# An MLP on the unscaled input: the norm's factor moved behind the two products

## The chip, the cores and the metric

One core of one Trainium2 chip runs the kernel. The metric is the device time of one execution in microseconds (us); lower is better. The kernel before takes 3491.68 us (median of 3 executions, 3488.53 to 3492.76).

## What is computed

The reference is a model of two blocks with 256 tokens and 1024 channels. The change touches only the last step of each of the two layers of the second block:

```
def second_block(...):
    h = x
    for i in range(DEPTH):          # DEPTH = 2
        ...
        h = h + memory_cross_attention(rmsnorm_2(h, ln_x[i]), ...)
        hn = rmsnorm_2(h, ln_mlp[i])
        h = h + jnp.square(jax.nn.relu(hn @ mlp_w1[i])) @ mlp_w2[i]
```

`rmsnorm_2(h, w)` is h times w (by channel) times s (by token), with s = 1/sqrt(mean(h*h) + 1e-6) over the 1024 channels. `mlp_w1` is 1024 x 4096, `mlp_w2` 4096 x 1024. Since s is positive and one number for each token, relu(s a) squared is s*s times relu(a) squared, and s*s = 1/(mean + eps).

## The kernel before

**Layout.** Activations lie with channels on the 128 partitions: `x` is the residual stream, eight chunks (DC = 8) of 128 channels by 256 tokens, in fp32. A *pair* is two chunks, 128 x 512. The four pairs are the four *banks* in which a product with 1024 outputs leaves PSUM.

**Products in three passes.** A product of weight w and input x is made from splits: `high` is the value rounded to fp32r (a ScalarE, ACT, copy) and `low` the rest (a VectorE, DVE, subtraction). PE adds w_high x_high, w_high x_low and w_low x_high. Weights come through a ring of three slots, each used as two *pieces*. A piece is split by `split_high` (line 427, ACT) and `split_low` (line 439, DVE) and takes 48 matmuls of 256 columns on PE (lines 372 to 374 in `split_steps`, or lines 1830 to 1832 for the first piece of a product whose input arrives pair by pair). `split_high` of piece p waits until PE is done with piece p-2. Each engine runs its own written-out list of instructions in order; semaphores tie them together.

**Around the change.** `cross_*` ends with the product `x_o` (four pieces), whose four banks are added to x by `residual_bank` on DVE (line 631). Then, in `mlp_*` (lines 3138 to 3188):

1. ACT squares each pair of x into `z.sq` as its bank arrives (`block_norm_act`, line 545, the squares at line 552), and splits the first piece of `mlp1` before the last pair.
2. PE sums the squares over the channels with eight fp32 products against ones (`block_norm_pe`, line 536, products at line 541). The profile has two rows for each fp32 product.
3. ACT makes s from the sum with Ln and Exp (`roots_act`, lines 522 and 525).
4. DVE makes h = x * w * s, one chunk at a time (line 588), ACT takes its high part (line 453), DVE its low part (line 594), pair by pair (`norm_split_dve`, line 582). PE starts `mlp1` when the first pair is split.
5. `mlp1` is 16 pieces. Its outputs pass through ACT (Relu at line 3159, Square at 3164, Copy to fp32r at 3166) and DVE (line 3181), one bank for each piece.
6. `mlp2` is 16 pieces, four for each output bank, and `residual_bank` adds each bank to x (line 633). `x_complete` (line 637) is a one-element copy that signals the end of it.

In layer 0 two small steps of the next layer's filter net run beside pieces 28 to 31 (`net_pe`, `net_act`, `net_dve`: products at line 2403, Sin at line 2411, DVE steps at lines 2417 to 2423 and 960 to 976). Layer 1 then starts with `filter_*`: ACT squares x (line 2466), PE sums the squares (line 541). After layer 1 the output is written by one DMA (line 3299).

Of the kernel before, what the change touches and what calls it, by code (L numbers as in the profile page):

```python
# [13 lines left out]
F32 = mybir.dt.float32  # L14
# [3 lines left out]
ALU = mybir.AluOpType  # L18
ACT = mybir.ActivationFunctionType
AX = mybir.AxisListType.X  # L20

P = 128
# [116 lines left out]
def two_blocks(nc, a, upto=99):  # L139
    ctx = ExitStack()  # L140
    with ctx:
# [275 lines left out]
        def split_linear(*what, between=None, **how):  # L417
            for p in split_steps(*what, **how):
                if between:
                    between(p)  # L420
# [115 lines left out]
        def block_norm_pe(sq):  # L536
            b = acquire("act")
            for c in range(DC):
                if c % 2 == 0:
                    TE.wait_ge(S["squares"], S.nth(TE, "squares"))  # L540
                m = mm(ps[:, b, 0:T], C["ones"], sq[:, c, :], start=(c == 0), stop=(c == DC - 1))  # L541
            m.then_inc(S["tile_for_act"], 1)
            frees(b, "roots")
# [87 lines left out]
        def residual_bank(b):  # L631

            VE.tensor_tensor(x[:, 2 * b:2 * b + 2, :], take("dve").rearrange("p (c n) -> p c n", c=2),
                x[:, 2 * b:2 * b + 2, :], ALU.add).then_inc(S["residual_in"], 1)
            VE.wait_ge(S["residual_in"], S.nth(VE, "residual_in"))

        def x_complete(name="x_new"):
            VE.tensor_copy(small[:, 1:2], small[:, 0:1]).then_inc(S[name], 1)
            VE.wait_ge(S[name], S.nth(VE, name))
# [1655 lines left out]
        def second_places():  # L2295
# [72 lines left out]
            back(after_norm)  # L2368
            z.act_high, z.act_low = parts(r.split(D_FF // P * T)), parts(r.split(D_FF // P * T))
            z.h_high = parts(uvr_r[:, 4096:4096 + DC * T])  # L2370
            z.relu = [parts(uvr[:, 6144 + i * 512:6144 + (i + 1) * 512]) for i in range(2)]
            z.act = [parts(uvr[:, 7168 + i * 512:7168 + (i + 1) * 512]) for i in range(2)]
            return z

        def rewind(r, to):
# [718 lines left out]
        def cross_dve(L):  # L3094
            z = z2

            def head_norm(dst, gain, name):
                norm_dve()
                for k in range(2):
                    d = dst.rearrange("p (i k) n -> p k i n", k=2)[:, k]  # L3100
                    signal = name if k else "dve_step"
                    VE.scalar_tensor_tensor(out=d, in0=d, scalar=V[gain][:, 2 * L + k:2 * L + k + 1],
                        in1=z.rs, op0=ALU.mult, op1=ALU.mult).then_inc(S[signal], 1)
                    VE.wait_ge(S[signal], S.nth(VE, signal))
            split_low()
            split_low()
            for b in range(4):
                residual_bank(b)
                split_low()
            x_complete()  # L3110
            split_low()
            block_norm_dve(z.rs, V["ln_x"][:, 8 * L:8 * L + 8], name="h_part")
            split_low()
            split_x_dve(h, h_low, z.h_high)
            split_low()
            head_norm(z.xk, "x_kn", "xk_ready")
            for _ in range(5):
                split_low()
            split_low()
            head_norm(z.xq, "x_qn", "xq_ready")  # L3120
            split_low()

            def out(i):
                VE.tensor_copy(h[:, 2 * i:2 * i + 2, :],
                    take("dve").rearrange("p (c n) -> p c n", c=2)).then_inc(S["o_out"], 1)
                VE.wait_ge(S["o_out"], S.nth(VE, "o_out"))
            attention_dve(4, z.xp, None, 256 ** -0.5, z.xst, out)
            split_x_dve(h, h_low, z.h_high)
            for b in range(4):
                if b < 2:  # L3130
                    split_low()
                residual_bank(b)
            x_complete()

        NF = D_FF // P // 2
        NET_BESIDE = (12, 14)

        def mlp_pe(L):
            z = z2
            block_norm_pe(z.sq)  # L3140
            split_linear("mlp1", z.h_high, h_low, DC, D_FF, "act", "relu_out", first="x_split")
            out = split_steps("mlp2", z.act_high, z.act_low, D_FF // P, D, "dve", "residual_in", first="act_split")
            for n, _ in enumerate(out):
                if L < DEPTH - 1 and n in NET_BESIDE:
                    net_pe(L + 1, NET_BESIDE.index(n))

        def mlp_act(L):
            z = z2
            block_norm_act(z.sq, z.rs, "residual_in", split_high)
            split_x_act(h, z.h_high, "h_part")  # L3150
            split_high()
            for p in range(2, 2 * NF + 2):
                if p < 2 * NF:
                    split_high()
                if L < DEPTH - 1 and p - 2 - NF in NET_BESIDE:
                    net_act(L + 1, NET_BESIDE.index(p - 2 - NF))
                if p - 2 < NF:
                    i = p - 2
                    SE.activation(z.relu[i % 2], take("act").rearrange("p (c n) -> p c n", c=2),
                        ACT.Relu).then_inc(S["relu_out"], 1)  # L3160
                    SE.wait_ge(S["relu_out"], S.nth(SE, "relu_out"))
                    if i >= 2:
                        SE.wait_ge(S["act_split"], NF * L + i - 1)
                    SE.activation(z.act[i % 2], z.relu[i % 2], ACT.Square).then_inc(S["act_step"], 1)
                    SE.wait_ge(S["act_step"], S.nth(SE, "act_step"))
                    SE.activation(z.act_high[:, 2 * i:2 * i + 2, :], z.act[i % 2], ACT.Copy).then_inc(S["act_high"],
                        1)
                    SE.wait_ge(S["act_high"], S.nth(SE, "act_high"))

        def mlp_dve(L):  # L3170
            z = z2
            split_low()
            norm_split_dve(z.rs, V["ln_mlp"][:, 8 * L:8 * L + 8], h_low, z.h_high)
            split_low()
            for p in range(2, 2 * NF + 3):
                if p < 2 * NF:
                    split_low()
                if p - 2 < NF:
                    i = p - 2
                    VE.wait_ge(S["act_high"], S.nth(VE, "act_high"))  # L3180
                    VE.tensor_tensor(z.act_low[:, 2 * i:2 * i + 2, :], z.act[i % 2],
                                     z.act_high[:, 2 * i:2 * i + 2, :].bitcast(F32), ALU.subtract)\
                        .then_inc(S["act_split"], 1)
                elif p - NF >= 6 and (p - NF) % 4 == 2:
                    residual_bank((p - NF) // 4 - 1)
                if L < DEPTH - 1 and p - 2 - NF in NET_BESIDE:
                    net_dve(L + 1, NET_BESIDE.index(p - 2 - NF))
            x_complete()
# [168 lines left out]
```

## Time and profile before

| what | value |
|---|---|
| median of 3 executions | 3491.68 us |
| the profiled execution's own time | 3490.48 us |
| its span in the trace | 3488.7 us |
| PE busy | 3348.3 us (96%) |
| DVE busy | 2120.4 us (61%) |
| ACT busy | 1776.2 us (51%) |
| mean granted TensorE clock | 0.98 of full |

The span runs from the first to the last instruction; the execution's own time is 1.8 us longer. PE is the TensorE matmul, PEld its weight load, which overlaps it. In a row of the timeline a matmul's duration is longer than the distance to the next one, because matmuls are pipelined: the starts tell the rate. `[3.55 <-X]` at the end of a row is the idle time of that engine before the row, and what ended it. L541 is line 541.

### The profile page before, as it was taken

To read this page: it belongs to the slowest core of one execution; us is meant where nothing else is said; L and a number is where in the kernel's file an instruction comes from. 1 tells how busy PE (TensorE), PEld (TensorE's weight loads), DVE (VectorE), ACT (ScalarE), POOL (GpSimd) and SP (SyncE) were. 2 spreads that over 40 slices of the span, in tenths; PEclk is the share of its full clock that TensorE was granted. 3 is DMA by queue.
4 is the path that set the end of the run, shared out by engine and by line. 5 is a ranking of instruction groups with operands and counts; after the bars stand their busy time and mean duration, and the time that the engine had idled before them with its cause. 6 is when DMAs were issued, how large, how long until landed. Compare 5 with 4: busy or idle time off the path is not lost.

```text
span 3488.7 us, 56333 instructions
## 1 busy us (share of the span) xinstructions
PE 3348.3 (96%) x23414; PEld 3098.7 (89%) x23414; DVE 2120.4 (61%) x3180; ACT 1776.2 (51%) x2702; POOL 636.5 (18%) x260
## 2 busy tenths in 40 slices
PE   6889999999999889999999999999999999999899
PEld 6879999998888779999988887979989988899899
DVE  7654956657777556946655665565645456755543
ACT  4524556664444545566655554455446444545462
POOL 0000886650000004976620000000000000000000
PEclk8979999999999999999999999999999999999999
DMA  7433554448887424544456663433435633244355
GB/s 251 133 133 115 170 180 141 140 158 286 272 275 245 147 79 153 181 158 139 140 194 194 198 194 122 148 109 122 169 133 169 176 115 121 88 158 159 108 181 133
DMA packets 263697, 565.59 MB, mean 162 GB/s; under 512 B 15438, under 2 KB 93714, under 8 KB 262674
## 3 DMA queue, kind: packets, MB, share of 16 engines
q1 hardware_dynamic: 263444, 561.99, 49.0%
q8 instruction: 187, 3.06, 0.4%
q14 instruction: 66, 0.54, 0.1%
HBM read 560.89 MB, written 1.05 MB: 161 GB/s over the span
## 4 chain that ended last, share of the span: by engine, by line
PE 84%; DVE 7%; ACT 3%; DMA 3%; POOL 2%; issue 1%; SPq 0%; DVEq 0%; ACTq 0%
PE ps L372 9%; PE ps L374 9%; PE ps L373 9%; PE ps L1830 7%; PE ps L1831 7%; PE ps L1832 7%; PE ps L1912 6%; PE ps L1914 6%; PE ps L1913 6%; PE ps L1878 3%; POOL uvr_split L2230 2%; DVE ring_split L445 2%; PE ps L502 1%; PE ps L728 1%; PE ps L541 1%
## 5 line engine op out<-in xcount | busy, mean ns | idle before, releaser
L2230 POOL TENSOR_TENSOR uvr_split<-uvr,high_split 128x1024 fp32r<-128x1024 f32 x172 | 432.0, 2515 | 1060.5 <-ACT high_split L1959 1060.5
L1832 PE MATMUL ps<-consts_sb_split,uvr_split 128*128 128x256 f32 x2048 | 579.1, 283 | 0.0
L1959 ACT ACTIVATE high_split<-uvr 128x1024 fp32r<-128x1024 f32 x342 | 360.9, 1056 | 236.5 <-PE ps L1914 172.5
L374 PE MATMUL ps<-uvr_split,ring_split 128*128 128x256 f32 x1680 | 478.6, 285 | 0.0
L1831 PE MATMUL ps<-ht_split,high_split 128*128 128x256 f32 x1488 | 423.7, 285 | 0.0
L445 DVE TENSOR_TENSOR ring_split<-big,high_split 128x2048 fp32r<-128x2048 f32 x111 | 251.8, 2268 | 267.3 <-ACT high_split L437 266.2
L445 DVE TENSOR_TENSOR ring_split<-big,hot_split 128x2048 fp32r<-128x2048 f32 (+2 forms) x111 | 248.6, 2240 | 268.3 <-ACT hot_split L437 266.9
L1830 PE MATMUL ps<-consts_sb_split,high_split 128*128 128x256 f32 x1392 | 402.9, 289 | 6.8 <-DVE ht_split L577 3.8
L1913 PE MATMUL ps<-uvr_split,hot_split 128*128 128x512 f32 x1024 | 398.5, 389 | 0.0
L1832 PEld LDWEIGHTS ps<-consts_sb_split,uvr_split 128*128 128x128 f32 x2048 | 392.0, 191 | 0.0
L488 ACT ACTIVATE big<-ps 128x512 f32<-128x512 f32 (+1 forms) x226 | 132.3, 586 | 404.1 <-PE ps L374 240.5
L374 PEld LDWEIGHTS ps<-uvr_split,ring_split 128*128 128x128 f32 x1680 | 325.0, 193 | 0.0
L374 PE MATMUL ps<-rest_split,ring_split 128*128 128x256 f32 x1048 | 295.5, 282 | 0.0
L1831 PEld LDWEIGHTS ps<-ht_split,high_split 128*128 128x128 f32 x1488 | 288.5, 194 | 0.1
L373 PE MATMUL ps<-ht_split,high_split 128*128 128x256 f32 (+1 forms) x1000 | 284.6, 285 | 0.0
L437 ACT ACTIVATE hot_split<-big 128x2048 fp32r<-128x2048 f32 (+2 forms) x111 | 207.8, 1872 | 149.2 <-PE ps L374 118.5
L437 ACT ACTIVATE high_split<-big 128x2048 fp32r<-128x2048 f32 x111 | 210.3, 1895 | 143.7 <-PE ps L374 121.4
L373 PE MATMUL ps<-ht_split,hot_split 128*128 128x256 f32 x992 | 282.3, 285 | 0.0
L2143 DVE TENSOR_TENSOR uvr_split<-uvr,high_split 128x1024 fp32r<-128x1024 f32 x170 | 208.2, 1225 | 119.3 <-ACT high_split L1959 117.3
L1830 PEld LDWEIGHTS ps<-consts_sb_split,high_split 128*128 128x128 f32 x1392 | 267.2, 192 | 9.2 <-issue 4.2
L1912 PE MATMUL ps<-high_split,hot_split 128*128 128x512 f32 x680 | 265.7, 391 | 1.7 <-DVE hot_split L2146 1.6
L1914 PE MATMUL ps<-high_split,hot_split 128*128 128x512 f32 x680 | 264.7, 389 | 0.0
(449 smaller groups left out, 8640.0 us busy)
## 6 DMA issues: line engine op xcount, KB each, us to landing
uvr<-peer_uv SPq DMA_DIRECT2D x512, 512.0 KB, 3.8
big<-mlp_w SPq DMA_DIRECT2D x32, 2048.0 KB
big<-w_in SPq DMA_DIRECT2D x26, 2048.0 KB
uvr<-mod_w SPq DMA_DIRECT2D x56, 512.0 KB, 6.8
big<-peer_w_q SPq DMA_DIRECT2D x8, 2048.0 KB
big<-hy_w_in SPq DMA_DIRECT2D x6, 2048.0 KB
big<-mod_w SPq DMA_DIRECT2D x24, 512.0 KB, 3.9
big<-mod_w SPq DMA_DIRECT2D x8, 1024.0 KB
```

The source lines that it names most:

```text
L373: mm(out, wh, x_low[:, k, :], start=False, stop=False)
L374: m = mm(out, wl, x_high[:, k, :], start=False, stop=en)
L437: SE.activation(high_part(p, w), w, ACT.Copy).then_inc(S["w_high"], 1)
L445: VE.tensor_tensor(piece(p, ring_r), w, high_part(p, w).bitcast(F32), ALU.subtract)\
L1830: mm(out, w_high, x_high, start=start, stop=False, **kw)
L1831: mm(out, w_high, x_low, start=False, stop=False, **kw)
L1832: return mm(out, w_low, x_high, start=False, stop=stop, **kw)
L1912: mm(out, p_high[:, tok], expert_high(e)[:, f], start=False, stop=False, skip_group_check=True)
L1913: mm(out, p_high[:, tok], expert_low(e)[:, f], start=False, stop=False, skip_group_check=True)
L1914: m = mm(out, p_low[:, tok], expert_high(e)[:, f], start=False, stop=False, skip_group_check=True)
L1959: SE.activation(expert_high(e), expert(e), ACT.Copy).then_inc(S["expert_high"], 1)
L2230: GE.tensor_tensor(expert_low(j), expert(j), expert_high(j).bitcast(F32), ALU.subtract)\
```

## The change

The MLP's input is no longer normalised. ACT multiplies each chunk of x by the norm's weight and rounds it (`mlp_high`), DVE makes `mlp_low` = x * w - high in one instruction. Both are done per residual pair, inside the loop over the banks of `x_o` (`scaled_low` is called for pairs 0 and 1 after bank 1, then after banks 2 and 3). The squares are taken after the whole of x is there, into `h`; PE sums them after the second piece of `mlp1`. ACT evicts mean + eps with one Identity (before `split_high` of piece 4), DVE takes its reciprocal (before `split_low` of piece 8), and each output bank of `mlp2` is multiplied by it in PSUM before it is added to x (`scaled_residual_bank`). Ln and Exp of this norm, the products x * w * s, and the wait of `mlp1` on them are gone. Two buffers move: `mlp_high` lies where `relu` and `act` lay, and these lie where `h_high` lay.

```diff
+            z.mlp_high, z.mlp_low = parts(uvr_r[:, 6144:8192]), split_at_(0, DC * T)
+            z.relu = [parts(uvr[:, 4096 + i * 512:4096 + (i + 1) * 512]) for i in range(2)]
+            z.act = [parts(uvr[:, 5120 + i * 512:5120 + (i + 1) * 512]) for i in range(2)]
+            z.rs2 = z.rs6[:, 0:1, :]
...
                 residual_bank(b)
+                for c in ((), (0, 1), (2,), (3,))[b]:
+                    scaled_low(L, c)
             x_complete()
 
+        def scaled_low(L, c):
+            gain = V["ln_mlp"][:, 8 * L:8 * L + 8]
+            VE.wait_ge(S["x_high"], S.nth(VE, "x_high", 2))
+            for k in (2 * c, 2 * c + 1):
+                m = VE.scalar_tensor_tensor(out=z2.mlp_low[:, k, :], in0=x[:, k, :], scalar=gain[:, k:k + 1],
+                    in1=z2.mlp_high[:, k, :].bitcast(F32), op0=ALU.mult, op1=ALU.subtract)
+            m.then_inc(S["x_split"], 1)
+
+        def scaled_residual_bank(b):
+            t, dst = take("dve").rearrange("p (c n) -> p c n", c=2), x[:, 2 * b:2 * b + 2, :]
+            VE.tensor_tensor(t, t, z2.rs2.to_broadcast([P, 2, T]), ALU.mult).then_inc(S["dve_step"], 1)
+            VE.wait_ge(S["dve_step"], S.nth(VE, "dve_step"))
+            VE.tensor_tensor(dst, t, dst, ALU.add).then_inc(S["residual_in"], 1)
+            VE.wait_ge(S["residual_in"], S.nth(VE, "residual_in"))
...
         def mlp_pe(L):
-            block_norm_pe(z.sq)
-            split_linear("mlp1", z.h_high, h_low, DC, D_FF, "act", "relu_out", first="x_split")
+            first = split_steps("mlp1", z.mlp_high, z.mlp_low, DC, D_FF, "act", "relu_out", first="x_split")
+            for n, _ in enumerate(first):
+                if n == 1:
+                    block_norm_pe(h)
+                    mean_in[L] = expected["roots"]
...
         def mlp_act(L):
-            block_norm_act(z.sq, z.rs, "residual_in", split_high)
-            split_x_act(h, z.h_high, "h_part")
+            gain = V["ln_mlp"][:, 8 * L:8 * L + 8]
+            for c in range(0, DC, 2):
+                if c == DC - 2:
+                    split_high()
+                SE.wait_ge(S["residual_in"], S.nth(SE, "residual_in"))
+                for k in (c, c + 1):
+                    SE.activation(z.mlp_high[:, k, :], x[:, k, :], ACT.Copy, scale=gain[:, k:k + 1])\
+                        .then_inc(S["x_high"], 1)
+            SE.wait_ge(S["x_new"], S.nth(SE, "x_new"))
+            for c in range(0, DC, 2):
+                SE.activation(h[:, c:c + 2, :], x[:, c:c + 2, :], ACT.Square).then_inc(S["squares"], 1)
+                SE.wait_ge(S["squares"], S.nth(SE, "squares"))
             split_high()
             for p in range(2, 2 * NF + 2):
+                if p == 4:
+                    SE.activation(z.rs2[:, 0, :], take("act")[:, 0:T], ACT.Identity, scale=1.0 / D, bias=eps_col)\
+                        .then_inc(S["roots"], 1)
...
         def mlp_dve(L):
             split_low()
-            norm_split_dve(z.rs, V["ln_mlp"][:, 8 * L:8 * L + 8], h_low, z.h_high)
             split_low()
             for p in range(2, 2 * NF + 3):
+                if p == 8:
+                    VE.wait_ge(S["roots"], mean_in[L])
+                    VE.reciprocal(z.rs2, z.rs2).then_inc(S["dve_step"], 1)
...
-                    residual_bank((p - NF) // 4 - 1)
+                    scaled_residual_bank((p - NF) // 4 - 1)
```

What this does to the order of the instructions is best seen on two engines. First DVE, from the last pieces of `x_o` to the first of `mlp1`, before (`xt` is x, `ring_split` a weight's low part, `ht` is h, `uvr_split` its high part):

```order
L633 TENSOR_TENSOR xt<-ps,xt 128x512 x3
L638 COPY small<-small 128x1
L445 TENSOR_TENSOR ring_split<-big,high_split 128x8x256
L588 SCALAR_TENSOR_TENSOR ht<-xt,vecs_sb,big 128x256 x4
L594 TENSOR_TENSOR ht_split<-ht,uvr_split 128x512
L588 SCALAR_TENSOR_TENSOR ht<-xt,vecs_sb,big 128x256 x2
L594 TENSOR_TENSOR ht_split<-ht,uvr_split 128x512
L588 SCALAR_TENSOR_TENSOR ht<-xt,vecs_sb,big 128x256 x2
L594 TENSOR_TENSOR ht_split<-ht,uvr_split 128x512 x2
L445 TENSOR_TENSOR ring_split<-big,hot_split 128x8x256
```

and in the changed kernel, from bank 1 on (`rest_split` is `mlp_low`):

```order
L633 TENSOR_TENSOR xt<-ps,xt 128x512
L3143 SCALAR_TENSOR_TENSOR rest_split<-xt,vecs_sb,uvr_split 128x256 x4
L633 TENSOR_TENSOR xt<-ps,xt 128x512
L3143 SCALAR_TENSOR_TENSOR rest_split<-xt,vecs_sb,uvr_split 128x256 x2
L633 TENSOR_TENSOR xt<-ps,xt 128x512
L3143 SCALAR_TENSOR_TENSOR rest_split<-xt,vecs_sb,uvr_split 128x256 x2
L638 COPY small<-small 128x1
L445 TENSOR_TENSOR ring_split<-big,high_split 128x8x256
L445 TENSOR_TENSOR ring_split<-big,hot_split 128x8x256
```

The split of the input now stands ahead of the split of the first weight piece (L445), and the norm's eight products x * w * s are gone.

Second PE, the sum of the squares in layer 1, before:

```order
L374 MATMUL ps<-uvr_split,ring_split 128x256
L541 MATMUL ps<-big,consts_sb 128x256 x8
L1830 MATMUL ps<-uvr_split,hot_split 128x256
L1831 MATMUL ps<-ht_split,hot_split 128x256
L1832 MATMUL ps<-uvr_split,ring_split 128x256
```

and in the changed kernel, 96 matmuls (two pieces) after the start of `mlp1`:

```order
L373 MATMUL ps<-rest_split,high_split 128x256
L374 MATMUL ps<-uvr_split,ring_split 128x256
L541 MATMUL ps<-ht,consts_sb 128x256 x8
L372 MATMUL ps<-uvr_split,hot_split 128x256
L373 MATMUL ps<-rest_split,hot_split 128x256
```

The eight products stood between the last matmul of `x_o` and the first of `mlp1`; now they stand between matmuls of `mlp1`.

## Rows read from the trace of the kernel before

**Rows 1.** The profile's page: busy time of each engine.

```profile
PE 3348.3 (96%) x23414; PEld 3098.7 (89%) x23414; DVE 2120.4 (61%) x3180; ACT 1776.2 (51%) x2702; POOL 636.5 (18%) x260
```

**Rows 2.** Timeline of PE, layer 0 (start, duration, engine, line, count, idle before).

```profile
2617.02 0.28 PE L374 MATMUL ps<-uvr_split,ring_split 128*128 128x256 f32 x1
2617.14 3.62 PE L541 MATMUL ps<-big,consts_sb 128*128 128x256 f32 x16
2624.31 0.55 PE L1830 MATMUL ps<-uvr_split,high_split 128*128 128x256 f32 x1 [3.55 <-DVE ht_split L594]
```

**Rows 3.** Timeline of DVE, the same place.

```profile
2617.41 0.69 DVE L633 TENSOR_TENSOR xt<-ps,xt 128x512 f32<-128x512 f32 x1 [5.07 <-PE ps L374]
...
2618.32 2.29 DVE L445 TENSOR_TENSOR ring_split<-big,high_split 128x2048 fp32r<-128x2048 f32 x1
...
2624.08 0.88 DVE L588 SCALAR_TENSOR_TENSOR ht<-xt,vecs_sb,big 128x256 f32<-128x256 f32 x2
```

**Rows 4.** Timeline of ACT, the same place.

```profile
2618.13 0.63 ACT L552 ACTIVATE big<-xt 128x512 f32<-128x512 f32 x1 [3.12 <-DVE xt L633]
2620.88 0.47 ACT L522 ACTIVATE big<-ps,small 128x256 f32<-128x256 f32 x1 [2.11 <-PE ps L541]
...
2626.92 1.90 ACT L437 ACTIVATE hot_split<-big 128x2048 fp32r<-128x2048 f32 x1
```

**Rows 5.** Timeline of ACT in block one: instructions with a column of numbers as operand.

```profile
290.36 1.30 ACT L562 ACTIVATE consts_sb_split<-ht,modv 128x256 fp32r<-128x256 f32 x3 [0.61 <-DVE ht L570]
```

**Rows 6.** Timeline of ACT and DVE in the steady part of mlp1.

```profile
2643.42 1.92 ACT L437 ACTIVATE high_split<-big 128x2048 fp32r<-128x2048 f32 x1 [2.04 <-PE ps L374]
```

```profile
2645.37 2.29 DVE L445 TENSOR_TENSOR ring_split<-big,high_split 128x2048 fp32r<-128x2048 f32 x1 [2.87 <-ACT high_split L437]
```

**Rows 7.** Groups of DVE instructions: reciprocals, a fill in PSUM (busy, mean ns, idle before).

```profile
L694 DVE RECIPROCAL big<-big 128x2 f32<-128x2 f32 x36 | 5.9, 164 | 29.1 <-ACT big L676 28.6 <-DVE small L2861 0.3
...
L2138 DVE MEMSET ps<- 128x512 f32 x8 | 3.9, 485 | 1.5 <-DVE ps L2138 1.1 <-DVE big L2118 0.4
...
L2092 DVE RECIPROCAL uvr<-uvr 128x8 f32<-128x8 f32 x4 | 0.8, 203 | 0.1
```

**Rows 8.** Timelines of DVE, ACT and PE near the end of layer 0's mlp2.

```profile
2797.31 0.68 DVE L633 TENSOR_TENSOR xt<-ps,xt 128x512 f32<-128x512 f32 x1
...
2803.76 2.29 DVE L445 TENSOR_TENSOR ring_split<-big,hot_split 128x2048 fp32r<-128x2048 f32 x1 [2.50 <-ACT hot_split L437]
```

```profile
2801.30 0.42 ACT L2411 ACTIVATE uvr<-uvr 64x256 f32<-64x256 f32 x1 [4.93 <-DVE uvr L976]
```

```profile
2806.11 0.39 PE L372 MATMUL ps<-rest_split,hot_split 128*128 128x256 f32 x1 [0.20 <-DVE ring_split L445]
```

**Rows 9.** Timelines of DVE, ACT and PE where layer 1 begins.

```profile
2812.24 0.69 DVE L633 TENSOR_TENSOR xt<-ps,xt 128x512 f32<-128x512 f32 x1 [3.37 <-PE ps L374]
```

```profile
2814.48 2.62 ACT L2466 ACTIVATE big<-xt 128x512 f32<-128x512 f32 x4
```

```profile
2815.41 3.62 PE L541 MATMUL ps<-big,consts_sb 128*128 128x256 f32 x16
```

**Rows 10.** Timeline of DVE at the end of layer 1.

```profile
3482.75 0.69 DVE L633 TENSOR_TENSOR xt<-ps,xt 128x512 f32<-128x512 f32 x1 [7.15 <-PE ps L374]
```

**Rows 11.** Stretches: length, busy time (count) by engine, granted clock, DMA share, GB/s.

```profile
2620.76:2624.31 3.55, 0.00 (x1) 0.03 (x1) 2.48 (x6) 2.15 (x4) 0.00 (x0) 0.99 0.99 378
2624.31:2627.65 3.34, 3.34 (x16) 3.34 (x16) 3.25 (x7) 1.90 (x3) 0.00 (x0) 0.50 0.00 1
2627.65:2640.00 12.35, 12.35 (x104) 12.35 (x104) 5.66 (x5) 7.17 (x7) 0.00 (x0) 1.00 0.10 30
...
3296.66:3300.00 3.34, 3.34 (x16) 3.34 (x17) 3.25 (x7) 1.90 (x3) 0.00 (x0) 0.51 0.00 1
...
1259.86:1261.26 1.40, 0.00 (x0) 0.03 (x1) 1.26 (x3) 0.76 (x2) 0.00 (x0) 0.50 0.00 0
1261.26:1265.70 4.44, 4.44 (x21) 4.44 (x22) 1.66 (x3) 0.00 (x0) 0.00 (x0) 0.50 0.00 0
```

More of the change, by code:

```diff
@@ L2370, in second_places @@
             z.h_high = parts(uvr_r[:, 4096:4096 + DC * T])
-            z.relu = [parts(uvr[:, 6144 + i * 512:6144 + (i + 1) * 512]) for i in range(2)]
-            z.act = [parts(uvr[:, 7168 + i * 512:7168 + (i + 1) * 512]) for i in range(2)]
+            z.mlp_high, z.mlp_low = parts(uvr_r[:, 6144:8192]), split_at_(0, DC * T)
+            z.relu = [parts(uvr[:, 4096 + i * 512:4096 + (i + 1) * 512]) for i in range(2)]
+            z.act = [parts(uvr[:, 5120 + i * 512:5120 + (i + 1) * 512]) for i in range(2)]
+            z.rs2 = z.rs6[:, 0:1, :]
             return z
@@ L3132, in cross_dve @@
                 residual_bank(b)
+                for c in ((), (0, 1), (2,), (3,))[b]:
+                    scaled_low(L, c)
             x_complete()
+        def scaled_low(L, c):
[11 more added lines that the diff above has]
+            VE.wait_ge(S["residual_in"], S.nth(VE, "residual_in"))
+        mean_in = {}
         NF = D_FF // P // 2
@@ L3148, in mlp_act @@
             z = z2
-            block_norm_act(z.sq, z.rs, "residual_in", split_high)
-            split_x_act(h, z.h_high, "h_part")
+            gain = V["ln_mlp"][:, 8 * L:8 * L + 8]
[10 more added lines that the diff above has]
+                SE.wait_ge(S["squares"], S.nth(SE, "squares"))
             split_high()
             for p in range(2, 2 * NF + 2):
+                if p == 4:
+                    SE.activation(z.rs2[:, 0, :], take("act")[:, 0:T], ACT.Identity, scale=1.0 / D, bias=eps_col)\
+                        .then_inc(S["roots"], 1)
+                    SE.wait_ge(S["roots"], S.nth(SE, "roots"))
                 if p < 2 * NF:
@@ L3172, in mlp_dve @@
             split_low()
-            norm_split_dve(z.rs, V["ln_mlp"][:, 8 * L:8 * L + 8], h_low, z.h_high)
             split_low()
             for p in range(2, 2 * NF + 3):
+                if p == 8:
+                    VE.wait_ge(S["roots"], mean_in[L])
+                    VE.reciprocal(z.rs2, z.rs2).then_inc(S["dve_step"], 1)
+                    VE.wait_ge(S["dve_step"], S.nth(VE, "dve_step"))
                 if p < 2 * NF:
```

## The prediction

> **What bounds the kernel now.** I read the page first: PE is busy for 3348.3 of 3488.7 us [rows 1], so time is gained only where PE stands still or runs slowly, and any matmul put between others of an unbroken row is paid in full. Then I read the timelines of PE, DVE and ACT where the MLP begins in layer 0; layer 1 repeats it to the hundredth, 672.35 us later. The reader should see one chain [rows 2 to 4]. The last matmul of `x_o` starts at 2617.02. Behind it PE sums the squares (16 rows of L541 from 2617.14, the sum ready for ACT at 2620.88), then stands still for 3.55 us while ACT makes s, DVE multiplies and both split the first pair. The first matmul of `mlp1` starts at 2624.31, that is 7.17 us after the sum of the squares began, 3.7 of it the sum itself. Third, the stretches [rows 11]: behind that idle time PE has half the granted clock (0.50, which is 1.2 GHz) for 3.34 us and 15 matmuls start in it, one each 0.21 to 0.22 us; from 2627.65 the clock is full and they start each 0.12 us. From there to the end of `mlp2` PE has one gap, of 0.20 us, near the end in layer 0 [rows 8].
>
> **The start of mlp1 (gain).** Banks 0 to 2 of `x_o` arrive well before the end, and their scaled splits fit beside its matmuls: DVE stands still for 5.07 us ahead of the last bank and ACT for 3.12 us [rows 3, 4]. What counts is the last bank. Its addition starts at 2617.41 and ends at 2618.10 [rows 3]. Then ACT scales two chunks. Three instructions of this size with a column operand take 1.30 us in a row [rows 5], two about 0.91: 2619.05. DVE follows with two instructions of the L588 kind, 0.88 us [rows 3]: with 0.05 to start, 2619.98. The one-element copy and its waits take 0.2 (the addition ends at 2618.10, the next split starts at 2618.32), then `split_low` of piece 0 takes 2.29 [rows 3]; its high part has been ready since before ACT's idle time of 3.12 us. That ends at 2622.45, and PE starts some 0.15 us later, at 2622.6. So the split of the weight, formerly hidden under the sum of the squares, is now the end of the chain. The gain is 2624.31 - 2622.6 = **1.7 us** a layer.
>
> **The sum of the squares (loss).** It is not removed, it is moved to where PE has no gap. Sixteen rows take 3.62 us of which the last row's own length is 0.38, so they start 0.216 apart and hold PE for 16 x 0.216 = **3.5 us** a layer [rows 2]. Nothing hides them: PE is the bound there, and their input, four squares of 0.63 us [rows 4] made from about 2620.2 to 2622.8, is ready ten microseconds early. Before, the same products hid the weight split; that is why moving them loses more than removing the rest of the norm gains.
>
> **Second piece.** ACT now splits piece 1 after the squares, at about 2622.8 instead of 2626.92 [rows 4], DVE ends at about 2627.1, and PE needs it near 2629.9. No cost.
>
> **Mean and reciprocal.** ACT's eviction of the mean (0.47, as L522 [rows 4]) falls ahead of `split_high` of piece 4, where ACT stands still for 2.04 us [rows 6]. The reciprocal of 128x256 has no row. Two columns take 0.164 us and eight take 0.203 [rows 7], so 0.0065 a column, and 256 columns extrapolate to 1.8 us; the lower bound is the 0.4 to 0.5 us of a plain instruction of that width. DVE's idle ahead of `split_low` is 2.87 us [rows 6] and the split itself ends at 2647.66, while PE, which finished a piece at 2643.4, finishes the next 48 x 0.12 = 5.76 later, at 2649.2: 1.5 us to spare. So at either end it costs nothing; it would have to exceed 4 us.
>
> **The output banks (loss).** Each bank gets one more 128x512 instruction on DVE, from PSUM to PSUM. The nearest is the addition, 0.69 [rows 10], with 0.03 to start: **0.7 us**. The ends are 0.5, a fill of the same size in PSUM (0.485 [rows 7]), and 0.9, two instructions of the L588 kind for as many elements [rows 3]. Five of the eight banks arrive while DVE has idle time before the next split. Three are felt. In layer 0, bank 2 stands ahead of the net's chain of small steps on DVE, ACT's Sin at 2801.30 waits for that chain's last step, the split of the last piece follows the Sin on ACT, and PE is already waiting 0.20 us for it [rows 8]: all of the 0.7 us comes through. The last bank of layer 0 lets ACT square x for layer 1, first at 2814.48, whose first square ends about 0.3 us before PE turns to the sum at 2815.41 [rows 9]; of 0.7 us about 0.4 to 0.5 remain: 0.5. The last bank of layer 1 ends the kernel [rows 10]: 0.7.
>
> **The clock.** PE would stand still from about 2617.3 to 2622.6, 5.3 us instead of 3.55. After 3.55 us it had half the clock for 3.34 us in both layers [rows 11], in which 15 matmuls took 1.5 us more than 15 x 0.12. I take the same loss after the longer idle, so a difference of 0. The ends are: no low clock at all, -1.5 us a layer; or the low stretch twice as long. +1.5 a layer; the trace has a stretch of nearly that length, 1.40 idle and then 4.44 busy microseconds at 0.50 [rows 11]. The Trainium skill, TensorE: Matmul & The Clock Gate, section HAM oscillation, speaks against the change here: it says long gaps send the array back to the low clock and advises to keep it fed. By that rule the products that filled the gap were worth something where they stood, and the sum would lie nearer its upper end; the trace agrees as far as that the clock is low behind the gap (0.50), and has no gap of 5.3 us before dense fp32r work.
>
> **The sum.** Layer 0: -1.7 + 3.5 + 0.7 + 0.5 = +3.0. Layer 1: -1.7 + 3.5 + 0.7 = +2.5. Together **+5.5 us**: 3490.5 + 5.5 = 3496.0 against the profiled execution's own time. The median shown is 1.2 above that execution, so the median becomes 3497.2.
>
> **Rivals.**
> *The low clock lasts twice as long* (the side of slower). For it: the idle time grows by half and nothing runs in it; the place in [rows 11]. Against: behind 3.55 us it was the same 3.34 us twice. It gives 5.5 + 2 x 1.5 = +8.5, 3500.2. It decides at 0.2% from the half of it on: +7.0 is reached when the low stretch is longer by some 1.7 us a layer.
> *The low clock falls away or shortens*. For it: the old sum ended just before its idle stretch, and a different position of the gap may be judged differently. Against: the gap is longer. It gives 5.5 - 3.0 = +2.5, 3494.2.
> *The sum of the squares costs less inside mlp1*, since PE may have hidden slack, or its weight (the same ones for all eight) is cheap. Then 2 x 3.5 goes: -1.5, 3490.2. Against: starts 0.12 apart without a gap in [rows 2, 11] leave no slack.
> *The change does not shorten the start*, because the early splits delay `residual_bank` or ACT. Against: the idle 5.07 and 3.12 us. It would give +8.9.
>
> **How the numbers follow.** About what a measurement of this kernel can tell from no change is 0.2%, or 7.0 us. The forecast has a chance of 0.60; its own spread of some 1.5 us puts a fifth of it beyond +7.0. The longer low clock has 0.16, the shorter 0.14, the cheap sum 0.05, the unshortened start 0.03; 0.02 stays for a fall of over 7 us, which no case here gives, as even all gains together make about -4.5. Slower: 0.12 + 0.13 + 0.03 = 0.28. Faster: 0.02. The rest, 0.70, is within 0.2%. The range goes from the shorter low clock less the 1.2 us between profiled execution and median, 3493.0, to the longer one with 1.8 us for the unknown prices, 3502.0.
>
> **What would show it.** In the profile of the changed kernel, layer 0: last matmul of `x_o` at 2617.0, first of `mlp1` at 2622.6, idle 5.3 released by L445 on DVE; 16 rows of L541 with no idle before, some 11.5 us plus the low clock's loss after that start; a stretch at 0.50 of about 3.4 us; a reciprocal near 1.8 us with no PE idle behind it; PE idle of 0.9 in place of 0.20 at the last piece of layer 0; two DVE rows of 0.7 at each bank, the last ending the kernel. I am wrong if the gap ends by another releaser, if PE has gaps in `mlp1`, or if the low stretches differ from 3.3 us.

## The result

The changed kernel takes 3496.95 us (median of 20 executions, 3491.19 to 3502.59) against 3490.61 us for the kernel before on the same chip (20 executions, 3484.35 to 3492.94): ratio 1.0021, 95% interval 1.0015 to 1.0027. In a second comparison it was 1.0022 (1.0011 to 1.0033), where 1.0018 had been expected. By the medians it is 6.3 us slower, by the ratio, which is not the quotient of the two medians, 7.3 us. The interval goes from 5.2 to 9.4 us, so the 0.2% (7.0 us) that the prediction took as its limit lies inside it. Forecast were 3497.2 us and +5.5 us.

The profiled execution has a span of 3494.3 us, 5.6 more than that of before [rows 1].

```profile
span 3494.3 us, 56331 instructions
PE 3350.0 (96%) x23414; PEld 3100.5 (89%) x23414; DVE 2124.8 (61%) x3182; ACT 1777.8 (51%) x2708; POOL 637.0 (18%) x260
```

The place where the MLP begins, layer 0, in the timelines of PE, DVE and ACT:

```profile
2613.54 0.28 PE L374 MATMUL ps<-uvr_split,ring_split 128*128 128x256 f32 x1
2618.91 0.58 PE L1830 MATMUL ps<-uvr_split,high_split 128*128 128x256 f32 x1 [5.10 <-DVE ring_split L445]
```

```profile
2613.86 0.69 DVE L633 TENSOR_TENSOR xt<-ps,xt 128x512 f32<-128x512 f32 x1 [2.15 <-PE ps L374]
2615.59 0.88 DVE L3143 SCALAR_TENSOR_TENSOR rest_split<-xt,vecs_sb,uvr_split 128x256 fp32r<-128x256 f32 x2 [1.04 <-ACT uvr_split L3179]
2616.39 0.15 DVE L638 COPY small<-small 128x1 f32<-128x1 f32 x1
2616.57 2.29 DVE L445 TENSOR_TENSOR ring_split<-big,high_split 128x2048 fp32r<-128x2048 f32 x1
```

```profile
2614.58 0.91 ACT L3179 ACTIVATE uvr_split<-xt,vecs_sb 128x256 fp32r<-128x256 f32 x2 [2.06 <-DVE xt L633]
2616.57 2.62 ACT L3183 ACTIVATE ht<-xt 128x512 f32<-128x512 f32 x4 [1.08 <-DVE small L638]
2619.22 1.91 ACT L437 ACTIVATE hot_split<-big 128x2048 fp32r<-128x2048 f32 x1
```

This is the forecast chain: last addition, two scalings on ACT (0.91), two splits on DVE (0.88), the one-element copy, and then the 2.29 us of the weight split L445, which the trace names as what ended PE's idle time. From the last matmul of `x_o` to the first of `mlp1` it is now 5.37 us; in [rows 2] it was 7.29. PE now stands still for 5.10 us in one piece, where in [rows 2] it stood still for 3.55.

Two pieces later comes the sum of the squares (timeline of PE):

```profile
2632.37 0.28 PE L374 MATMUL ps<-uvr_split,ring_split 128*128 128x256 f32 x1
2632.49 3.62 PE L541 MATMUL ps<-ht,consts_sb 128*128 128x256 f32 x16
2635.76 0.47 PE L372 MATMUL ps<-uvr_split,high_split 128*128 128x256 f32 x1
2636.06 0.28 PE L373 MATMUL ps<-rest_split,high_split 128*128 128x256 f32 x1
```

It starts without idle time, its 16 rows are those of [rows 2], and the next piece starts 3.27 us later (with 0.30 instead of 0.12 to its second matmul). 3.27 + 0.18 = 3.45 us a layer, in a row of matmuls that has no gap.

The stretches behind the idle time, layer 0 and layer 1 (columns as in [rows 11]):

```profile
2613.82:2618.91 5.09, 0.00 (x0) 0.00 (x0) 3.93 (x5) 3.15 (x6) 0.00 (x0) 0.77 0.79 276
2618.91:2623.37 4.46, 4.46 (x21) 4.46 (x22) 2.21 (x1) 2.19 (x2) 0.00 (x0) 0.50 0.40 156
...
3297.24:3302.62 5.38, 5.38 (x25) 5.38 (x26) 2.29 (x1) 2.17 (x2) 0.00 (x0) 0.50 0.35 133
```

The granted clock fell while PE was still idle (0.77 is the mean of that stretch), and then 4.46 and 5.38 us of matmuls ran at 0.50, where it was 3.34 in both layers before. With its part in the idle time the low stretch is 6.83 us long in both layers:

```profile
2616.54:2623.37 6.83, 4.46 (x21) 4.46 (x22) 4.50 (x2) 4.43 (x5) 0.00 (x0) 0.50 0.62 237
...
3295.79:3302.62 6.83, 5.38 (x25) 5.39 (x26) 3.69 (x2) 3.56 (x4) 0.00 (x0) 0.50 0.49 185
```

The reciprocal, near the middle of `mlp1` (timeline of DVE):

```profile
2664.01 1.75 DVE L3215 RECIPROCAL big<-big 128x256 f32<-128x256 f32 x1
2667.03 2.29 DVE L445 TENSOR_TENSOR ring_split<-big,high_split 128x2048 fp32r<-128x2048 f32 x1 [1.27 <-ACT high_split L437]
```

1.75 us, and DVE is still idle for 1.27 us behind it: no cost. The ends of the layers, in the timelines of PE and DVE (against [rows 8 to 10]):

```profile
2805.39 0.39 PE L372 MATMUL ps<-rest_split,hot_split 128*128 128x256 f32 x1 [0.93 <-DVE ring_split L445]
...
2815.27 3.69 PE L541 MATMUL ps<-big,consts_sb 128*128 128x256 f32 x16 [0.42 <-ACT big L2468]
```

```profile
3487.65 0.70 DVE L3150 TENSOR_TENSOR ps<-ps,big 128x512 f32<-128x512 f32 x1 [7.14 <-PE ps L374]
3488.38 0.69 DVE L3152 TENSOR_TENSOR xt<-ps,xt 128x512 f32<-128x512 f32 x1
```

PE waits 0.93 us instead of 0.20 for the last piece of layer 0, and 0.42 us for the first square of layer 1; the multiplication (0.70) stands ahead of the last addition.

**Where the time went.** I take each MLP as a stage from the start of the last matmul of `x_o` to the start of the last of `mlp2` (before, layer 0: 2617.02 to 2811.85). Microseconds from the two traces:

| part | before | changed | difference |
|---|---|---|---|
| start to the last matmul of x_o, layer 0 | 2617.02 | 2613.54 | -3.48 |
| MLP stage, layer 0 | 194.83 | 197.59 | +2.76 |
| layer 1 up to the last matmul of x_o | 477.52 | 480.73 | +3.21 |
| MLP stage, layer 1 | 193.06 | 195.47 | +2.41 |
| last matmul to the end | 6.26 | 7.00 | +0.74 |
| span | 3488.69 | 3494.33 | +5.64 |

The first and third rows hold, but for the 0.42 us, instructions that the change does not touch. What the change itself does is 2.76 + 0.42 + 2.41 + 0.74 = **+6.3 us**. The rest of those two rows is looked at with the second run of the kernel before and with the run of both edits.

### The profile page after: what moved, and what is told of

Read it like the earlier page. It is cut to its first block, busy times and chain, and to the rows that moved or that the text cites. A ratio compares the mean times of both kernels' runs of the same rounds, so it can differ in the third digit from the quotient of the medians.

```text
span 3494.3 us, 56331 instructions
## 1 busy us (share of the span) xinstructions
PE 3350.0 (96%) x23414; PEld 3100.5 (89%) x23414; DVE 2124.8 (61%) x3182; ACT 1777.8 (51%) x2708; POOL 637.0 (18%) x260
## 4 chain that ended last, share of the span: by engine, by line
PE 84%; DVE 7%; ACT 3%; DMA 2%; POOL 2%; issue 1%; DVEq 0%; SPq 0%; ACTq 0%
PE ps L372 9%; PE ps L374 9%; PE ps L373 9%; PE ps L1830 7%; PE ps L1831 7%; PE ps L1832 7%; PE ps L1912 7%; PE ps L1914 6%; PE ps L1913 6%; PE ps L1878 3%; DVE ring_split L445 2%; POOL uvr_split L2230 2%; PE ps L541 1%; PE ps L502 1%; DMA big<-mod_w 1%
## 5 line engine op out<-in xcount | busy, mean ns | idle before, releaser
L445 DVE TENSOR_TENSOR ring_split<-big,high_split 128x2048 fp32r<-128x2048 f32 x111 | 251.8, 2269 | 270.7 <-ACT high_split L437 270.1
L445 DVE TENSOR_TENSOR ring_split<-big,hot_split 128x2048 fp32r<-128x2048 f32 (+2 forms) x111 | 248.7, 2240 | 271.6 <-ACT hot_split L437 270.8
L372 PE MATMUL ps<-uvr_split,high_split 128*128 128x256 f32 (+1 forms) x840 | 242.4, 289 | 8.1 <-DVE ring_split L445 5.0
L372 PE MATMUL ps<-uvr_split,hot_split 128*128 128x256 f32 (+1 forms) x840 | 242.3, 288 | 4.9 <-DVE ring_split L445 4.0
```

The source lines that it names most:

```text
L372: mm(out, wh, x_high[:, k, :], start=st, stop=False)
L445: VE.tensor_tensor(piece(p, ring_r), w, high_part(p, w).bitcast(F32), ALU.subtract)\
```

## The experiments

Theory: the change pays 3.5 us a layer for products that formerly ran while PE had nothing else to do, pays again in clock for the emptier gap, and gains only 1.9 because a weight split takes the place of the norm as the end of the chain. Main rival: the scaled banks or the weight split cost it, wherever the sum stands. Each median is compared with the kernel before on the same chip. The changed kernel itself was run again on the chip of the first three experiments (3497.91 us); on the other chips its ratio has to stand in for it. Since executions of one kernel spread over some 10 us, I read the two MLP stages of each trace as well; they repeat to 0.1 us, but for the low clock in them.

**The sum of the squares back in the gap.**

```diff
-            for n, _ in enumerate(first):
-                if n == 1:
-                    block_norm_pe(h)
-                    mean_in[L] = expected["roots"]
+            block_norm_pe(z.sqm)
+            mean_in[L] = expected["roots"]
+            for _ in first:
+                pass
...
                     SE.activation(z.mlp_high[:, k, :], x[:, k, :], ACT.Copy, scale=gain[:, k:k + 1])\
                         .then_inc(S["x_high"], 1)
+                SE.activation(z.sqm[:, c:c + 2, :], x[:, c:c + 2, :], ACT.Square).then_inc(S["squares"], 1)
+                SE.wait_ge(S["squares"], S.nth(SE, "squares"))
             SE.wait_ge(S["x_new"], S.nth(SE, "x_new"))
-            for c in range(0, DC, 2):
-                SE.activation(h[:, c:c + 2, :], x[:, c:c + 2, :], ACT.Square).then_inc(S["squares"], 1)
-                SE.wait_ge(S["squares"], S.nth(SE, "squares"))
```

(The Identity that evicts the mean moves ahead of piece 1 with it.)

> The changed kernel, but the squares are taken pair by pair as the banks arrive (into a place of their own) and PE sums them between x_o and mlp1, as before the change; the scaled split of x and the scaled banks stay. My theory: the loss of the change is the sum of the squares standing inside mlp1 (3.5 us a layer) and the low clock behind a gap of 5.1 us (about 2 us a layer). With the sum in the gap, PE stands still for only 1.8 us ahead of mlp1, which still starts 5.4 us after the last matmul of x_o; no low clock. Against the changed kernel -7.0 - 4.0 = -11, so about 4.7 us faster than the kernel before (0.9987). Rival: the sum costs the same wherever it stands and the loss comes from the scaled banks and the weight split; then within 1 us of the changed kernel (1.002). If only the clock theory is wrong: -7, about 1 us faster than before.

Measured: 3484.28 us, ratio 0.9982 (0.9973 to 0.9991), 5.0 us under before and 13.6 under the changed kernel on the same chip. Timeline of PE, and the stretch behind its gap:

```profile
2616.00 3.62 PE L541 MATMUL ps<-big,consts_sb 128*128 128x256 f32 x16
2621.26 0.39 PE L1830 MATMUL ps<-uvr_split,high_split 128*128 128x256 f32 x1 [1.64 <-DVE ring_split L445]
```

```profile
2621.30:2626.00 4.70, 4.70 (x39) 4.70 (x40) 2.29 (x1) 0.86 (x1) 0.00 (x0) 1.00 0.38 146
```

The start of `mlp1` is where it was, 5.38 us after `x_o`, the same wait ends the gap, but the sum is in it and the clock behind it is 1.00. The stages are 192.17 and 189.67 us: 5.4 and 5.8 less than in the changed kernel, 11.2 together, as the theory had it. The scaled banks and the weight split at the end of the gap are still there, so the rival falls. The idea of the change is sound; where it puts the sum loses the time.

**The first weight piece split early.**

```diff
                 residual_bank(b)
+                if b == 2:
+                    split_low()
...
             for c in range(0, DC, 2):
-                if c == DC - 2:
+                if c == DC - 4:
                     split_high()
```

(and `mlp_dve` begins with one `split_low` less.)

> The changed kernel, but the first weight piece of mlp1 is split before the last bank of x_o is added (split_high ahead of bank 2 on ACT, split_low behind bank 2 on DVE). The sum of the squares stays inside mlp1. My theory: split_low of 2.29 us is the end of the chain that starts mlp1, so the gap on PE falls from 5.1 to 2.8 us and is ended by DVE's scaled split: -4.6 us against the changed kernel, plus 0 to -3 by a shorter low clock; so 0 to +2 us against the kernel before (1.0000 to 1.0006). Rival: another wait ends the gap (the last bank's own chain through ACT takes longer); then the time is that of the changed kernel.

Measured: 3491.74 us, ratio 1.0005 (0.9996 to 1.0014), inside what was expected of the ratio, but by a mechanism that neither side had. Timeline of PE:

```profile
2614.83 0.28 PE L374 MATMUL ps<-uvr_split,ring_split 128*128 128x256 f32 x1
2614.95 0.28 PE L1830 MATMUL ps<-uvr_split,high_split 128*128 128x256 f32 x1
...
2624.88 0.40 PE L372 MATMUL ps<-uvr_split,hot_split 128*128 128x256 f32 x1 [4.01 <-DVE ring_split L445]
```

and of ACT:

```profile
2615.88 0.91 ACT L3181 ACTIVATE uvr_split<-xt,vecs_sb 128x256 fp32r<-128x256 f32 x2 [3.71 <-DVE xt L633]
2617.87 2.62 ACT L3185 ACTIVATE ht<-xt 128x512 f32<-128x512 f32 x4 [1.08 <-DVE small L638]
2620.52 1.91 ACT L437 ACTIVATE hot_split<-big 128x2048 fp32r<-128x2048 f32 x1
```

With its weight ready, `mlp1` starts 0.12 us after `x_o`, without any idle time, on the three pairs that have been split already, and the fourth is there when it gets to it. Then it runs into piece 1 and waits 4.01 us, since ACT, in its fixed order, makes the four squares (2.62 us) ahead of that piece's split. So the split of piece 0 was indeed what held the start, more so than thought, and the next thing late is the split of piece 1. Stages: 196.03 and 194.13 us, 1.6 and 1.3 less than in the changed kernel. That is 2.9 together where at least 4.6 was expected; the rest of the 6.2 us by which the median fell does not stand in the stages.

**Both.** The two edits together.

> Both edits at once: the sum of the squares back in the gap, and the first weight piece split early. My theory: PE goes from x_o to the sum and from there to mlp1 almost without idle time; mlp1 starts 3.7 us after the last matmul of x_o instead of 5.4 (7.3 before the change); no low clock. Against the changed kernel 2 x (1.7 + 3.5 + 2.0) = -14.4, so 8 us faster than before (0.9977). Rival: the gains do not add, since the sum of the squares is then itself the end of the chain and the last square on ACT is late: -11 against the changed kernel as in the run with the sum in front alone.

Measured: 3484.95 us, ratio 0.9982 (0.9971 to 0.9993): 4.3 us under before, where 8 were expected; the stages, though, are 190.29 and 187.77 us, 4.5 and 5.3 less than before and 7.3 and 7.7 less than in the changed kernel, as expected. Timeline of PE:

```profile
2623.47 3.62 PE L541 MATMUL ps<-big,consts_sb 128*128 128x256 f32 x16
2626.74 0.47 PE L1830 MATMUL ps<-uvr_split,high_split 128*128 128x256 f32 x1
```

PE goes from `x_o` through the sum into `mlp1` without a gap. The missing microseconds lie ahead of layer 0's MLP: its last matmul of `x_o` stands at 2623.35. The same program was run again.

> The version with both edits once more. In the first profile its two MLP stages were 4.5 and 5.3 us shorter than before, but the last matmul of x_o in layer 0, ahead of which no instruction differs, came at 2623.4 instead of 2617.0, with 123 us of low clock before it instead of 106. My theory: that part of the kernel is drawn anew in each execution and has nothing to do with the edit; then this run shows another value of it, and the same 190.3 and 187.8 us for the two stages. Median 8 us under before. Rival: the edit makes the build slow at the start for a reason of its own; then x_o ends again near 2623 and the median stays 4 us under before.

Measured: 3480.26 us, 0.9985 (0.9976 to 0.9994), 6.5 us under before. The stages are 190.28 and 187.77 again, and that matmul stands at 2611.15. The position is drawn anew in each execution; the edit does not set it. Over the fourteen traces of this study that matmul stands between 2608.6 and 2623.4 us, with 96 to 126 us of low clock ahead of it, mostly later where there is more. This is also the likely source of the table's first row (102 us of low clock ahead of it in the changed kernel, 106 before). The median lies between the two theories' values.

**The kernel before against itself.**

> The kernel before against itself: 1.000, and its second profile shows how far the stages without any change differ between two executions. My theory: the MLP stages are 194.8 and 193.1 us again, and layer 1 ahead of its MLP takes 477.5 us again or differs by its low-clock stretches alone.

Measured: 1.0005 (0.9996 to 1.0014). The first stage is 194.83 again. The second is 194.25 instead of 193.06, and layer 1 ahead of it takes 475.58 instead of 477.52, with nothing changed. What differs is the low clock: behind the same gap of 3.55 us in layer 1, 6.2 us of `mlp1` ran at half clock and not 3.4; and further on in layer 1 a place that had half clock in the first trace, behind a gap of 2.84 us, had none in the second. The same place in before (upper) and in the changed kernel (lower):

```profile
2989.50:2992.90 3.40, 3.40 (x9) 2.69 (x8) 3.37 (x3) 0.00 (x0) 0.00 (x0) 0.50 1.04 397
```

```profile
2989.50:2995.40 5.90, 5.90 (x14) 4.73 (x15) 5.68 (x7) 1.09 (x1) 0.00 (x0) 0.50 0.97 355
```

Unchanged code, and a low stretch of another length behind the same gap. From the start behind that gap to the next one this costs 1.24 us (16.53 against 17.77). An earlier place in layer 1 does the same, again before (upper) and changed (lower):

```profile
2839.31:2842.72 3.41, 3.41 (x18) 3.41 (x18) 2.41 (x6) 0.00 (x0) 0.00 (x0) 0.50 0.00 0
```

```profile
2838.41:2845.24 6.83, 6.83 (x33) 6.83 (x33) 2.86 (x6) 0.35 (x1) 0.00 (x0) 0.50 0.00 0
```

From the end of layer 0's MLP to the next gap behind this place it is 2.08 us more (55.42 against 53.34), of which 0.42 is the wait for the first square. The two places and the 0.42 make up the table's third row (+3.21) to 0.1 us. Over the fourteen traces that stretch of the program takes 475.3 to 483.8 us, rising with the low clock in it (6.8 to 20.5 us). In both traces of the changed kernel it took 480.7 us, and 475.3 to 483.8 in those of its variants; whether the change draws it towards long low stretches or luck did, these runs do not settle.

**The gap filled.**

```diff
+            b = acquire("act")
+            acquired["act"] -= 1
+            for _ in range(11):
+                mm(ps[:, b, 0:T], C["ones"], consts[:, 0:T], start=True, stop=True)
             for n, _ in enumerate(first):
```

> The changed kernel with 11 fp32 products (22 rows, 4.75 us) that compute nothing of use, put on PE right behind x_o, into a bank that mlp1 overwrites. They fill the gap of 5.1 us and end before mlp1 can start. My theory of the clock: the low clock comes from the idle gap; filled, it is gone, and the 20 matmuls at half rate cost nothing more: -2.0 us a layer, -4 against the changed kernel (about +2.3 against before). Rival: the low clock has nothing to do with the idle gap, or its loss is hidden later: same time as the changed kernel, or up to 1 us slower for the extra products.

Measured: 3494.53 us, ratio 1.0015 (1.0006 to 1.0024); the changed kernel's 1.0021 is within that interval, so the median alone does not tell. The trace does:

```profile
2613.35 4.91 PE L3165 MATMUL ps<-consts_sb 128*128 128x256 f32 x22
2618.61 0.39 PE L1830 MATMUL ps<-uvr_split,high_split 128*128 128x256 f32 x1 [0.35 <-DVE ring_split L445]
```

```profile
2618.60:2622.00 3.40, 3.39 (x28) 3.40 (x29) 1.15 (x1) 2.19 (x2) 0.00 (x0) 1.00 0.53 207
```

`mlp1` starts at the same distance, 5.38 us, but at full clock: stages 195.65 and 193.11 us, 1.9 and 2.4 less than in the changed kernel, with 22 useless rows more. So the low clock does come from the idle gap. All traces together say the same: each of the eight starts of `mlp1` behind a gap of 5.1 us (four traces, two layers) had low clock, so had the four behind 3.55 us, and none of the fourteen behind 1.64 us or less (seven traces) had any. The sum of the squares ahead of `mlp1`, when it leaves a short gap as in the run with the sum in front, is therefore worth more than its own time. The Trainium skill, TensorE: Matmul & The Clock Gate, section HAM oscillation, tells of matmuls that start at the low clock behind each wait for data, and advises to restructure the loop so that PE stays warm; these rows agree (0.50 behind the idle 5.10 us, 1.00 behind the filled gap). Layer 1 drew 20.5 us of low clock ahead of its MLP in this trace, which took back 3.0 of the 4.3 us.

**One product of eight.** The other seven chunks' squares are left out of the mean.

```diff
-                    block_norm_pe(h)
+                    b = acquire("act")
+                    TE.wait_ge(S["squares"], S.nth(TE, "squares", 4))
+                    mm(ps[:, b, 0:T], C["ones"], h[:, 0, :], start=True, stop=True).then_inc(S["tile_for_act"], 1)
+                    frees(b, "roots")
```

> The changed kernel with one of the eight products of the sum of squares; the squares of the other seven chunks are left out of the mean. My theory: each row inside mlp1 costs its full 0.216 us, 14 rows a layer: -3.0 us a layer, -6.0 against the changed kernel, so as fast as before (1.0000). Rival: mlp1 has slack that hides part of them: 0 to -3.

Measured: 3491.00 us, ratio 1.0005 (0.9995 to 1.0015), as expected. Timeline of PE:

```profile
2639.49 0.60 PE L3166 MATMUL ps<-ht,consts_sb 128*128 128x256 f32 x2
2639.74 0.47 PE L372 MATMUL ps<-uvr_split,high_split 128*128 128x256 f32 x1
```

The sum takes 0.25 us from start to start instead of 3.27, so 3.0 a layer come off in full. The stages are 2.4 and 2.7 us shorter; behind this trace's gaps 6.0 and 6.1 us of low clock took back the difference.

**No scaling of the banks.** The output of `mlp2` lacks the factor 1/(mean + eps).

```diff
-                    scaled_residual_bank((p - NF) // 4 - 1)
+                    residual_bank((p - NF) // 4 - 1)
```

> The changed kernel without the multiplication of the output banks of mlp2 by 1/(mean + eps); the output lacks that factor. My theory: three of the eight multiplications are felt, bank 2 and bank 3 of layer 0 and the last of the kernel: -0.7 - 0.4 - 0.7 = -1.9 us against the changed kernel. Rival: the multiplications delay every bank and the weight split behind it: -0.73 x 8 = -5.8.

Measured: 3490.15 us, ratio 1.0007 (0.9998 to 1.0015), which is some 5 us less than the changed kernel and nearer the rival. But the stages say otherwise: 196.88 and 195.13 us, 0.71 and 0.34 less (the second with 4.6 instead of 5.4 us of low clock, which is 0.35 of it), and the end 0.74 less. The expected places give 0.71 + 0.42 + 0.74 = 1.9. The rest is layer 1 ahead of its MLP, 475.29 us with 6.8 us of low clock instead of 480.73 with 17.1. The rival's delay of each bank would stand in the stages, and does not. Why the median falls by more than 1.9 stays open: the draw of the low clock is one candidate, and it was not tried apart.

**The net's steps ahead of bank 2**, on top of both edits.

```diff
+                if L < DEPTH - 1 and p - 2 - NF in NET_BESIDE:
+                    net_dve(L + 1, NET_BESIDE.index(p - 2 - NF))
+                if p - 2 >= NF and p - NF >= 6 and (p - NF) % 4 == 2:
+                    scaled_residual_bank((p - NF) // 4 - 1)
-                elif p - NF >= 6 and (p - NF) % 4 == 2:
-                    scaled_residual_bank((p - NF) // 4 - 1)
-                if L < DEPTH - 1 and p - 2 - NF in NET_BESIDE:
-                    net_dve(L + 1, NET_BESIDE.index(p - 2 - NF))
```

> The version with both edits (sum of squares in the gap, first weight piece split early), and in layer 0 the net's small steps on DVE stand ahead of bank 2 instead of behind it. My theory: the idle 0.93 us of PE ahead of the last piece of mlp2 goes: -0.9 us against the version with both edits. Rival: the bank then ends late and delays the last weight split by itself: no change.

Measured: 3473.83 us (5 executions), ratio 0.9957 (0.9944 to 0.9969). The stage of layer 0 falls from 190.29 to 189.29, the idle 0.93 us and a little more, as expected; layer 1 stays at 187.77. The median fell by far more than that, so it was run again.

> The version with both edits and the net's steps ahead of bank 2, once more. Its first five executions had a median 14.8 us under before, where the stages account for 10. My theory: it is 1 us faster than the version with both edits, and the rest is the drawing of the low-clock stretches; now between -8 and -12 against before. Rival: it is faster by 11 us for a reason that the stages do not show; again -15.

Measured: 3477.82 us, ratio 0.9976 (0.9967 to 0.9985), 8.9 us under before, with the same two stages. The first 14.8 was, at least in part, a favourable draw.

**A version that beats both.** From the changed kernel: pieces 0 and 1 split early, the squares behind both splits, the squares added up by DVE, one product on PE, the net first.

```diff
             for c in range(0, DC, 2):
-                if c == DC - 2:
+                if c >= DC - 4:
                     split_high()
...
+                if p in (3, 4):
+                    VE.wait_ge(S["squares"], squares_at[L])
+                    for w in ((4,), (2, 1))[p - 3]:
+                        VE.tensor_tensor(h[:, 0:w, :], h[:, 0:w, :], h[:, w:2 * w, :], ALU.add)\
+                            .then_inc(S["sum_part"], 1)
+                        VE.wait_ge(S["sum_part"], S.nth(VE, "sum_part"))
...
+                if n == 5:
+                    b = acquire("act")
+                    TE.wait_ge(S["sum_part"], 3 * (L + 1))
+                    mm(ps[:, b, 0:T], C["ones"], h[:, 0, :], start=True, stop=True).then_inc(S["tile_for_act"], 1)
+                    frees(b, "roots")
```

> From the changed kernel: both first weight pieces of mlp1 are split early (ACT splits piece 0 ahead of bank 2 and piece 1 ahead of bank 3; DVE splits piece 0 behind bank 2, and piece 1 right behind the last scaled split), the net's steps stand ahead of bank 2, and the squares are taken behind both splits. DVE adds the eight chunks of squares to one in its idle time (1024, 512 and 256 columns), and PE has one fp32 product in place of eight, after piece 5; nothing is left out. My theory: mlp1 starts 0.12 us after the last matmul of x_o, PE waits once, some 0.8 us, for piece 1, and has no low clock; from the last matmul of x_o to that of mlp2 187.3 us in layer 0 and 185.7 in layer 1 (189.3 and 187.8 in the version with both edits and the net first; 194.8 and 193.1 before). That is 4 us less than that version and 14 less than before (0.996). Rival: PE waits for piece 1 some 4 us as in the run with the early split alone, since ACT is held up by the scaling of the last bank; then it is no faster than the version with both edits and the net first.

Measured: 3475.26 us (5 executions), ratio 0.9950 (0.9936 to 0.9964), 16 us under before. Timelines of PE and DVE:

```profile
2619.24 0.28 PE L1830 MATMUL ps<-uvr_split,high_split 128*128 128x256 f32 x1
...
2625.64 0.39 PE L372 MATMUL ps<-uvr_split,hot_split 128*128 128x256 f32 x1 [0.48 <-DVE ring_split L445]
```

```profile
2630.71 1.22 DVE L3220 TENSOR_TENSOR ht<-ht 128x1024 f32<-128x1024 f32 x1
2633.80 2.29 DVE L445 TENSOR_TENSOR ring_split<-big,hot_split 128x2048 fp32r<-128x2048 f32 x1 [1.88 <-ACT hot_split L437]
2636.61 1.14 DVE L3220 TENSOR_TENSOR ht<-ht 128x512 f32<-128x512 f32 x2
```

`mlp1` starts 0.12 us after `x_o` (last matmul at 2619.12), waits once, 0.48 us, for piece 1, and has no low clock. DVE's additions (1.22 and 1.14 us) fit into its idle time. The stages are 187.00 and 185.48 us, 7.8 and 7.6 less than before: 14.2 us after the 1.2 that the banks' scaling costs behind them. Here the gain of the unscaled input shows: it lets `mlp1` start on pairs that are there long before the mean is known. The early splits, the net's steps first and DVE's sum were not tried on the kernel before, so how much of the 14.2 us needs the unscaled input is not shown.

## Why the prediction was right, and where its terms were off

- **The start of mlp1.** Forecast -1.7 a layer, measured 7.29 - 5.37 = -1.9. The chain was as written; the last addition began 0.32 us after the last matmul of `x_o`, not 0.39, and PE followed the weight split by 0.05 us, not 0.15. That this split ends the chain was argued, and the run with the early split shows it.
- **The sum of the squares.** Forecast +3.5 a layer, measured 3.45. Shown twice: by the run with the sum in front, and by the run with one product.
- **The output banks.** Forecast 0.7, 0.5 and 0.7, measured 0.73 (0.93 for 0.20), 0.42 and 0.74. Reciprocal: extrapolated to 1.8, measured 1.75, no cost.
- **The clock.** Forecast no difference; this term was mis-sized, and low stretches other than 3.3 us were one of the prediction's own signs of being wrong. The matmuls at half clock lasted 4.46 and 5.38 us instead of 3.34, and by the stages cost +0.5 and +0.9 us. The rival "twice as long" was half true: the low stretch did double, from 3.4 to 6.8 us, but 2.37 and 1.45 us of it fell into the idle time, where no matmul ran. The filled gap shows that the idle time brings it about; the doubling is not tied to the longer gap alone, since layer 1 of the second trace of before has it behind the old 3.55 us.
- **The sum.** 2 x (-1.9 + 3.45) + 0.73 + 0.42 + 0.74 + 1.4 = 6.4 by terms, 6.3 by stages, against +5.5 forecast and a difference of the medians of 6.3. The ratio, 1.0021, lies just beyond the 0.2% to which "slower" had been given 0.28 and "the same" 0.70; the quotient of the medians, 1.0018, lies just below it. The change is that near to the limit, and the runs do not settle on which side it is.
- **Not foreseen.** The stretches without any change differ by 3 us each way between two traces. That +5.6 of the profiled executions is near +5.5 is partly luck: -3.5 ahead of layer 0's MLP and +2.8 in layer 1 (beside the 0.42) nearly cancel.

## What to carry to other kernels

Before moving a reduction off the critical chain, ask what it costs at the new place: work on the bounding engine is free only where that engine would wait anyway. Products that fill a gap there can also keep its clock up, if the gap that they leave is short: behind 1.64 us the clock was full, behind the 3.55 us of the kernel before it was low in spite of the same eight products. Deferring a scale past a product pays when the product then starts on data that are ready, so the operand behind it, here the split of the first two weight pieces, has to be moved forward in the same edit. On an engine that runs in a fixed order, look one item further than the stall that goes: here the four squares stood ahead of the next split.

## What the runs showed of the hardware that I had not expected

- The clock after an idle gap is not a fixed price. Behind the same 3.55 us gap in layer 1, 3.4 us of matmuls ran at half clock in one trace of the kernel before and 6.2 us in another; behind 5.1 us, 4.4 to 6.1 us; behind gaps of 1.64 us and 0.35 us there was none. Unchanged parts of the program move by several microseconds with it between executions (layer 1 ahead of its MLP: 475.3 us with 6.8 us of low clock, 483.8 with 20.5), so that stages read from traces resolve what medians of a dozen executions do not.
- DVE's reciprocal takes 1.75 us for 128x256 in fp32, where an addition of twice the width takes 0.69.
